# Reordered queues of the first tiles, and DMA transposes of normalised rows, keys and gated outputs from the third tile on, in a streaming encoder layer

### Which function is being tuned?

```python
h = rmsnorm(x, g_pre_mix)
u, zq, zf, zi, zg = split(h @ w_in)              # 1024 -> 5 x 512
y_pool = pool_mix(u)                             # trailing means over 2, 4, 8, 16 frames, per-group map
q = silu(zq); f = lb + (1 - lb) * sigmoid(zf); k = 1 - f; v = zi
o = recurrence(q, k, v, log f)                   # S <- f * S + k v^T, o = q S, 4 heads of 128
y_hg = rmsnorm(o, g_hg_norm) * silu(zg)
x = x + rmsnorm(concat(y_pool, y_hg) @ w_out, g_post_mix)
h2 = rmsnorm(x, g_pre_ffn)
x = x + rmsnorm((silu(h2 @ w_gate) * (h2 @ w_up)) @ w_down, g_post_ffn)   # 1024 -> 2816 -> 1024
```

### Which lines change?

From tile 3 on, N1T, N2T, NK and TL are transposing DMAs on SyncE's queue, SBUF to SBUF. N1T and N2T transpose all 128x1024 of an `xn` buffer at once into `actT` or `actF`; NK transposes one head's 128x512 keys of the tile into `nk` (four per tile); TL transposes the 128x512 of `yhg` into `yT`. New items scale in place: N1M and N2M on VectorE, TLM on ScalarE. Tiles 0 to 2 keep the transposes on TensorE. Semaphores `tr_nk`, `tr_y` and `tr_xn` tell of the landings, and the buffers' next writers wait for them. For the first tiles the list is rearranged: g projections ahead of those of tile 2, factors of tile 2's norm ahead of GM, copies of tile 2's N1T on ScalarE, the constants' transfers in an item CL of their own, the tail of tile 0 inside the mixer of tile 1. Block loads 1 to 3 are issued later, and SyncE waits for the x of tile 1 before it asks for that of tile 2.

```diff
 def mix2(t):
-    out = [[("NK", t, 0)]]
+    dma = by_dma(("TL", t))
+    out = [] if dma else [[("NK", t, 0)]]
     for j in range(ns(t)):
         pieces = sub_pieces(t, j)
         if j > 0:
             pieces[2] = pieces[2] + [("OY", t, j - 1)]
-            pieces[4] = pieces[4] + [("TL", t, j - 1)]
-        if j + 1 < ns(t):
+            pieces[4 if not dma else 3] += [("TL", t, j - 1)]
+            if dma:
+                pieces[8] = pieces[8] + [("TLM", t, j - 1)]
+        if j + 1 < ns(t) and not dma:
             pieces[6] = pieces[6] + [("NK", t, j + 1)]
...
     for i in range(4):
-        out += [("W", 1, "q", i), ("GM", 1, i), ("N1S", 2, i)]
-    out += w_units(0, "q")
-    for i in range(4):
-        out += [("W", 1, "v", i), ("N1R", 2, i), ("N1C", 2, i), ("N1T", 2, i)]
-    out += w_units(0, "v") + w_units(2, "f") + w_units(2, "q") + [("WPT",)]
+        out += [("W", 1, "q", i), ("N1S", 2, i), ("N1R", 2, i)]
+    out += w_units(0, "q") + [("CL",)]
+    out += [("GM", 1, i) for i in range(4)]
+    out += w_units(1, "v") + w_units(0, "v") + [("N1C", 2, 0)]
+    for j in range(4):
+        out += [("N1C", 2, j + 1)] if j < 3 else []
+        out += [("N1T", 2, j)]
+    out += w_units(1, "g") + w_units(0, "g") + w_units(2, "f") + w_units(2, "q") + [("WPT",)]
...
-    v2, g2 = w_units(2, "v"), w_units(2, "g")
-    fill = [v2[0:2] + w_units(1, "g") + v2[2:4],
-            w_units(0, "g") + w_units(0, "u") + w_units(1, "u") + [("E", 1, j) for j in range(4)],
-            w_units(2, "u") + g2[0:2], g2[2:4]]
+    fill = [w_units(2, "v"), w_units(0, "u") + w_units(1, "u") + [("E", 1, j) for j in range(4)],
+            w_units(2, "u"), w_units(2, "g")]
...
+             (3, 3): [("F", 0, 0, 0), ("F", 0, 0, 1), ("FQ", 0, 0)], (3, 4): [("GB", 2, 0)], (3, 5): [("FR", 0, 0)],
+             (3, 6): [("N2S", 0, 0), ("F", 1, 0, 0), ("F", 1, 0, 1), ("FQ", 1, 0)],
+             (3, 7): [("N2C", 0, 0), ("GB", 2, 1)], (3, 8): [("N2T", 0, 0), ("FR", 1, 0)]}
...
-    out += [("F", 0, 0, 0), ("F", 0, 0, 1), ("FR", 1, 3), ("N2C", 1, 2), ("N2S", 1, 3), ("N2T", 1, 2), ("FQ", 0, 0)]
-    out += [("N2C", 1, 3), ("N2T", 1, 3), ("FR", 0, 0), ("N2S", 0, 0), ("N2C", 0, 0), ("N2T", 0, 0)]
+    out += [("N2C", 1, 2), ("FR", 1, 3), ("N2S", 1, 3), ("N2T", 1, 2), ("N2C", 1, 3), ("N2T", 1, 3)]
@@ plan_a
-        for k, hs in enumerate((26, 28, 33, 36)):
-            side.setdefault(hs * per, []).append(("N1C", t2, k))
-        for k, hs in enumerate((30, 34, 37, 43)):
-            side.setdefault(hs * per, []).append(("N1T", t2, k))
+        for j in range(4):
+            side.setdefault((26 + 3 * j) * per, []).append(("N1C", t2, j))
+            side.setdefault((27 + 3 * j) * per, []).append(("N1T", t2, j))
+            side.setdefault((33 + 3 * j) * per, []).append(("N1M", t2, j))
@@ plan_b
+        if by_dma(("TL", t1)):
+            side.setdefault(3, []).append(("TLM", t1, 3))
...
+            if by_dma(("N2T", t1, j)):
+                side.setdefault(3 * j + 7, []).append(("N2C", t1, j))
+                side.setdefault(3 * j + 8, []).append(("N2T", t1, j))
+                side.setdefault(3 * j + 14, []).append(("N2M", t1, j))
...
                 side.setdefault(at + 2, []).append(("GB", t2, j))
+                if by_dma(("NK", t2)):
+                    side.setdefault(at + 2, []).append(("NK", t2, j))
...
+def by_dma(it):
+
+    return it[0] in ("N1T", "N2T", "NK", "TL") and it[1] >= 3
@@ place_blocks
-        if 2 <= n < NSLOT:
-            free = items.index(("N1R", 1, n)) + 1
+        if 1 <= n < NSLOT:
+            free = items.index((("N1R", 1, 1), ("N1R", 1, 3), ("W", 1, "f", 3))[n - 1]) + 1
@@ tensor_program, item P
+                if by_dma(("NK", t)):
+                    for hd in range(4):
+                        q.wait_ge(tr_nk[hd], 16 * (t - 2))
@@ scalar_program
+            elif k == "TLM":
+                t, j = it[1], it[2]
+                cols = yT_p[:, 4:8, j * 128:(j + 1) * 128]
+                q.wait_ge(tr_y, 16 * (4 * (t - 3) + j + 1))
+                h.activation(cols, cols, AF.Copy, scale=ghg).then_inc(S["tl_evac"], 1)
@@ vector_program
+            elif k in ("N1M", "N2M"):
...
+                q.wait_ge(tr_xn[tr_no[tr][0]], 16 * tr_no[tr][1])
+                h.tensor_tensor(rows, rows, g8.unsqueeze(2).to_broadcast([128, 8, 128]), ALU.mult).then_inc(
+                    S["n1t_evac" if k == "N1M" else "n2t_evac"], 1)
@@ sync_program
+        q.wait_ge(ld_x[1][3], 16)
...
+            elif k == "NK" and by_dma(it):
+                t, hd = it[1], it[2]
+                q.wait_ge(S["gb_nk"], no("GB", t, hd))
+                q.wait_ge(S["p_full"], no("P", t - 1, 3, 1))
+                h.dma_start(out=nk[:, :, hd * 128:(hd + 1) * 128], in_=nkT_p[:, hd, :], transpose=True).then_inc(
+                    tr_nk[hd], 16)
+            elif k == "TL" and by_dma(it):
+                t, j = it[1], it[2]
+                q.wait_ge(S["oy_done"], no("OY", t, j))
+                q.wait_ge(S["f_full"], no("F", t - 1, 3, 1))
+                h.dma_start(out=yT_p[:, 4:8, j * 128:(j + 1) * 128], in_=yhg[:, :], transpose=True).then_inc(tr_y, 16)
+            elif by_dma(it):
...
+                h.dma_start(out=dst[:, :, j * 128:(j + 1) * 128], in_=xn[xn_of[cst_it]][:, :], transpose=True).then_inc(
+                    tr_xn[tr_no[it][0]], 16)
```

More of the change, by code:

```diff
@@ L475, in build_program @@
                 rotation["P"] += 1
-        elif k in ("A", "E", "NK", "TL", "N1T"):
-            put(5, it)
-        elif k == "N2T":
+        elif k in ("A", "E") or (k in ("NK", "TL", "N1T") and not by_dma(it)):
+            put(4 + it[2] if k == "N1T" and it[1] == 2 else 5, it)
+        elif k == "N2T" and not by_dma(it):
             put(5 if it[1] == 2 else 5 + it[2] % 2, it)
@@ L499, in build_program @@
             nx += 1
+        if by_dma(it) and it[0] in ("N1T", "N2T"):
+            slot = xn_of[(it[0][0:2] + "C",) + it[1:]]
+            tr_cnt[slot] += 1
+            tr_no[it] = (slot, tr_cnt[slot])
         if it[0] in ("N1S", "N2S", "FQ", "OS", "DQ"):
@@ L738, in tensor_program @@
                         S["fold_full"], 1)
-            elif k in ("N1T", "N2T"):
+            elif k in ("N1T", "N2T") and not by_dma(it):
                 t, j = it[1], it[2]
@@ L793, in tensor_program @@
                 ins.then_inc(S["e_full"], 1)
-            elif k == "NK":
+            elif k == "NK" and not by_dma(it):
                 t, j = it[1], it[2]
@@ L853, in tensor_program @@
                 ins.then_inc(S["q_full"], 1)
-            elif k == "TL":
+            elif k == "TL" and not by_dma(it):
                 t, j = it[1], it[2]
@@ L1082, in vector_program @@
                 h.tensor_scalar(gpf_bc[:, :], gpf_bc[:, :], RD, None, ALU.mult).then_inc(S["gain"], 1)
-            elif k in ("N1T", "N2T"):
+            elif k in ("N1M", "N2M"):
+                t, j = it[1], it[2]
+                tr = (k[0:2] + "T", t, j)
+                rows = (actT_of(t) if k == "N1M" else actF_of(t))[:, :, j * 128:(j + 1) * 128]
+                g8 = gpre if k == "N1M" else gffn
+                q.wait_ge(tr_xn[tr_no[tr][0]], 16 * tr_no[tr][1])
+                h.tensor_tensor(rows, rows, g8.unsqueeze(2).to_broadcast([128, 8, 128]), ALU.mult).then_inc(
+                    S["n1t_evac" if k == "N1M" else "n2t_evac"], 1)
+            elif (k == "N1T" and it[1] < 2) or (k == "N2T" and not by_dma(it)):
                 t, j = it[1], it[2]
```

62 lines of the change are left out of this document (38 added, 24 removed), and 6 rows, old and new, of the table extra.

### Where does the old version spend its time?

How to read it: one execution, slowest core, us unless ns; L and a number is a source line. 1 busy time by engine, 2 the same in 40 slices (tenths; PEclk the granted TensorE clock), 3 DMA queues, 4 the chain that set the end, 5 groups by cost and what they waited for, 6 DMA issues and landing times.

```text
span 3017.3 us, 49805 instructions; the slowest of 8 cores (3004.6 to 3017.3 us)
## 1 busy us (share of the span) xinstructions
PE 2888.5 (96%) x17200; PEld 1379.0 (46%) x17200; DVE 1571.8 (52%) x2147; ACT 1167.5 (39%) x2474; POOL 398.3 (13%) x740
## 2 busy tenths in 40 slices
PE   4678999999999999999999999999999999999997
PEld 2334444444444444444444444444444444444443
DVE  4365455544655554465555446555554655555422
ACT  3353325344352434425343442534344353433311
POOL 2121110111111011111101111110111111010100
PEclk9879999999999999999999999999999999999998
DMA  7448775453634545363454536345453634545342
GB/s 193 65 103 204 174 199 185 147 196 137 206 130 159 180 146 196 137 206 125 161 183 142 200 133 210 120 162 186 141 202 130 210 120 163 189 137 178 133 171 104
DMA packets 79054, 487.68 MB, mean 162 GB/s; under 512 B 8941, under 2 KB 9389, under 8 KB 31834
## 3 DMA queue, kind: packets, MB, share of 16 engines
q1 hardware_dynamic: 65114, 425.40, 41.3%
q0 software_dynamic: 13696, 59.10, 8.2%
HBM read 450.41 MB, written 59.34 MB: 169 GB/s over the span
## 4 chain that ended last, share of the span: by engine, by line
PE 93%; DVE 2%; DMA 2%; issue 2%; ACT 1%; POOL 0%; DVEq 0%; SPq 0%; ACTq 0%; POOLq 0%
PE psum L882 41%; PE psum L896 20%; PE psum L765 11%; PE psum L871 7%; PE psum L759 7%; PE psum L748 2%; PE psum L825 1%; PE psum L787 1%; DMA xb<-x 1%; PE psum L850 1%; DVE fb L1127 1%; PE psum L812 1%; DMA hT<-w_pool 0%; DMA ring<-w_down 0%; PE psum L861 0%
## 5 line engine op out<-in xcount | busy, mean ns | idle before, releaser
L882 PE MATMUL psum<-actF,ring 128*128 128x512 bf16 x5632 | 1291.3, 380 | 13.9 <-DVE hT_s L1207 6.7
L882 PEld LDWEIGHTS psum<-actF,ring 128*128 128x128 bf16 x5632 | 527.8, 98 | 600.7 <-issue 23.5
L896 PE MATMUL psum<-ring,hT 128*128 128x512 bf16 x2816 | 659.2, 379 | 1.0 <-DVE hT L1207 1.0
L1207 DVE TENSOR_TENSOR hT<-sgate,psum 128x512 bf16<-128x512 bf16 x352 | 241.9, 687 | 599.7 <-PE psum L882 558.8
L896 PEld LDWEIGHTS psum<-ring,hT 128*128 128x128 bf16 x2816 | 272.5, 98 | 320.2 <-issue 3.5
L1053 ACT ACTIVATE sgate<-psum 128x512 bf16<-128x512 f32 x374 | 213.2, 570 | 400.8 <-PE psum L882 400.5
L765 PE MATMUL psum<-ring,actT 128*128 128x512 bf16 x1440 | 343.3, 382 | 0.0
L1004 ACT ACTIVATE Sbf<-S 128x512 bf16<-128x512 f32 x248 | 155.3, 626 | 346.0 <-DVE S L1159 346.0
L871 PE MATMUL psum<-ring,yT 128*128 128x512 bf16 x1024 | 227.7, 383 | 8.8 <-DVE hT L1207 2.6
L1249 POOL TENSOR_SCALAR stat<-stat 128x1 f32<-128x1 f32 (+2 forms) x218 | 48.6, 223 | 1402.0 <-ACT junk L1012 888.9
L759 PE MATMUL psum<-actT,ring 128*128 128x512 bf16 x960 | 227.2, 381 | 1.5 <-DVE actT L1092 1.5
(11 more groups left out here) (170 smaller groups left out, 2356.9 us busy)
## 6 DMA issues: line engine op xcount, KB each, us to landing
ring<-wgu_s SPq DMA_DIRECT2D x165, 1024.0 KB, 6.4
ring<-win_s SPq DMA_DIRECT2D x70, 1024.0 KB, 6.7
ring<-wdn_s SPq DMA_DIRECT2D x60, 1024.0 KB, 5.8
xb<-x SPq DMA_DIRECT2D x64, 512.0 KB, 9.2
y<-xb POOLq DMA_DIRECT2D x64, 512.0 KB, 5.2
ring<-wout_s SPq DMA_DIRECT2D x30, 1024.0 KB, 5.7
ring<-wdn_s SPq DMA_DIRECT2D x30, 768.0 KB, 5.7
ring<-w_gu POOLq DMA_DIRECT2D x11, 1024.0 KB, 15.2
```

The lines of the kernel that those rows point to most:

```text
L882: ins = h.matmul(bank(it)[:, 0:T], sv[:, 0 if k == "G" else 1, kc, lo:lo + 128], actF_of(t)[:, kc, 0:T], start=(kc == 0), stop=(kc == 7))
L896: ins = h.matmul(bank(key)[0:P, :], hT_of(t)[:, fc, j * 128:j * 128 + P], sv[:, f, :], start=(fc == 0), stop=(fc == NFC - 1))
L1207: h.tensor_tensor(hT_of(t)[:, fc, 0:T], sgate[:, g % 2, 0:T], bank(it)[:, 0:T], ALU.mult).then_inc(S["u_hm"], 1)
```

### How fast was the old version?

| what | value |
|---|---|
| median of 3 runs | 3017.57 us (3016.36 to 3020.34) |
| the profiled execution | 3018.86 us, span 3017.3 us on the slowest core |
| TensorE busy | 2888.5 us (96%), x17200 matmuls |
| VectorE, ScalarE, GpSimd busy | 1571.8, 1167.5, 398.3 us |
| DMA | 487.68 MB, mean 162 GB/s |
| spans of the 8 cores | 3004.6 to 3017.3 us, granted clock 0.984 to 0.988 |

### What was predicted before the run?

TensorE was taken to bound the kernel from tile 3 on, with waits and a partly lower clock in the first 450 us. 3018.9 - 75.6 - 28.8 = 2914.5 us profiled, less 1.3: 2913 us; own range 2885 to 2935, overall 2880 to 3000.

### Faster or slower?

Change in run time: -2.9%.

The changed kernel takes 2929.64 us (median of 4, 2928.27 to 2931.53) against 3017.12 us before: a ratio of 0.9709, 95% interval 0.9692 to 0.9725, so 87.5 us less. The forecast was 2913. In some executions of this and the following kernels one half of the chip ran at a lower clock; they are left out of every ratio and time here. The profiled execution took 2931.53 us, span 2930.0 us.

The account below looks back on a forecast made before the run.

Parts of the forecast that it names:

- Half one: From tile 3 on, four kinds of transposes leave TensorE: 5.4 us per tile, 75.6 us for 14 tiles.
- The size of the DMA's part: Per tile from tile 3, transposing transfers equal 12 of 256 KB, at 4.6 us of all engines each: 55 us, hidden.
- rival 1: From tile 3, DMA engines become the bound above 7.2 us per 256 KB: +265 us, 3254 us in all; chance 0.16.
- VectorE and SyncE's queue: In the periods, in-place multiplies at the PSUM price and transfer issues at 0.32 us, even 2 us, cost 0.
- Rival 2: Transfers in SyncE's queue land behind weight loads and engines wait: half the saving lost, 38 us, 2951 us; chance 0.14.
- Half two: The rearranged start gains 28.8 us, between 10 and 50.
- (a): Start: x of tile 1 gets the DMA engines to itself, 5.7 us gained.
- (b): Start: tile 2's normalisation no longer queues behind GM on GpSimd; between 0 and 8.3 us, taken as 0.
- (c): Start: constants asked for before the v projections, so TensorE's wait for w_pool goes: 16.1 us gained.
- (d): The short tile 0 leaves the end of the start, its projection going into earlier gaps: 7.0 us gained.
- the u block: Start, late next after (c): free after tile 2's f, some 15 us of projections as cover, taken to hold.
- Rival 3: The start gives nothing, each removed wait followed by another: 2942 us; chance 0.07.

Follow-up runs that it names:

- e7: Changed kernel with each multiplication one or two items behind its transposing transfer instead of five or six: ratio 1.0037, 3028.7 us.
- e3: Changed kernel with the out projection and transposes of the short tile 0 back at the end of the start: two executions, 2935.7 and 2939.6 us.
- e9: e3 with tile 3's four first transposing transfers five steps later and three steps of cover: ratio 0.9781, 2943 to 2966 us.
- e11: e9 with two of the four g projections of tile 2 moved to the third sub-tile: ratio 0.9759, 2944 to 2947 us.
- e1: Kernel before with the DMA transposes from tile 3 on and its old start kept: ratio 0.9752, 74.8 us off 3017.1.
- e10: Kernel before with only the DMA transposes and the early constants: ratio 0.9702, two runs of 2927.6 and 2927.8 us.
- e6: Changed kernel with two of the four g projections of tile 2 moved from the last to the third sub-tile: ratio 0.9718.
- e12: Kernel before with the DMA transposes, the early constants and x of tile 1 loaded first: ratio 0.9693, median 2925.35 us.

### Why was the prediction right in its first half and too high in its second?

**Half one: its price was right.** The period was forecast at 170.6 us and is 170.63. 75.6 us were forecast for the 14 tiles; alone they gave 74.8, and the table's second and third columns, before to after, 75.9. The price hangs on the 14 tiles, not on the 14 equal periods that the prediction wrongly counted. The transposes cost TensorE what their starts said in the earlier trace rows, and nothing took their place, because TensorE's next matmuls were ready. The busy times of the earlier trace rows, which the prediction calls agreeing, do not agree: 25.0 us for 256 transposes are 0.39 us for a group of four, against 0.22 from start to start, and it was the start-to-start time that came off. In every third period stands a wait of 1.0 to 1.4 us before the out projection; the kernel before had one of 0.6 to 0.9 us there.

**The size of the DMA's part: missed by a factor of three, without effect.** I took 4.6 us of all engines per 256 KB. The share of 0.60 is 102.4 us of a period, 17.9 more than the 84.5 before; over 12 that is 1.5 us. So 86 us of room met a need of 18, and rival 1, from 7.2 us on, was far off. The row I chose, half a load of x, is a landing time, which holds waiting in a queue; for the engines' own cost the low end, worked from GB/s and share (9 / 12 = 0.75 us per 256 KB), was nearer. Landing, the other use of such rows, was well taken: the groups of the DMA view of the changed kernel

```profile
xb<-x SPq DMA_DIRECT2D x64, 512.0 KB, 6.9
actT<-xn SPq DMA_TRANSPOSE x56, 3.9
nk<-nkT SPq DMA_TRANSPOSE x56, 2.4
yT<-yhg SPq DMA_TRANSPOSE x56, 4.6
actF<-xn SPq DMA_TRANSPOSE x56, 5.6
```

have medians of 2.4 to 5.6 us, within covers of 8.5 to 12. The load of x, 9.2 us in the earlier trace rows, is at 6.9 now.

Of the two rules that the prediction set against each other neither fits as it was used there. The Trainium skill's "VectorE: DVE Perf Modes", section on the three transpose paths, has 1309 ns for a 128x128 block on the crossbar; 17.9 us for 96 blocks are 0.19 us of all engines a block, and even as the time of one transfer eight blocks would take 10.5 us where 3.9 and 5.6 were measured. The Trainium skill's "Advanced Engine Details and Errata", section X-Bar Transpose, has trn2's transposing DMAs as fast as regular ones; at the old pace the tile's 3.1 MB were 9 us of all engines, and they took twice that.

**VectorE and SyncE's queue: 0, right.** N1M takes 1218 ns and N2M 1393, against 1219 out of PSUM. SyncE spends 1.2 us on most issues, four times the 0.32 I had a row for, inside the 2 us that the prediction allowed; the longest of the periods took 3.9 us, and the fourth of tile 3, in the first gate stage, 7.0:

```profile
1481.61 1.19 SPq L1445 DMA_TRANSPOSE yT<-yhg  x1
...
1561.28 0.33 SPq L1424 DMA_DIRECT2D ring<-win_s  x1
...
312.93 7.04 SPq L1455 DMA_TRANSPOSE actT<-xn  x1
```

**Rival 2, landing too late,** did not decide the changed kernel, but its condition and price were real: e7 took the cover away and lost 99 us, more than the half of the saving that I had put on it, and e3, e9 and e11 met it in one place of the start.

**Half two: the step that failed.** 28.8 us forecast, 11.5 to 12.7 measured, near the low end of the 10 to 50 that the prediction allowed. By terms: (a) 5.7 forecast, 2.3 measured by its removal, 3.0 in the mean of the cores at the first gate group. (b) taken as 0 and not tried by itself; its wait of 8.25 us is 1.87 us in the profile of after. (c) 16.1 forecast, 12.4 measured alone; beside the DMA transposes the ratios of e1 and e10 give 15 us, with intervals wide enough for 12 as well. (d) 7.0 forecast, minus 6.2 at the first gate group. In the mean of the cores these terms give 3.0 + 13.4 - 6.2 = 10.2 us up to the first gate group; 11.3 were measured. The gravest error is (d)'s: I counted the idle time and the work that leave the tail, and priced the place where they went as empty. The gaps of the last sub-tile were gaps of a chain: the work put in them needed the same VectorE and ScalarE. Its results also held the banks that the g projections wanted, but e6 shows that freeing these wins next to nothing. The prediction's own rule, to say what is late next, was applied to (c) and not to (d); and for (c) it named the u block, where the factors of tile 2's norm on GpSimd were what came late, by 3.1 us. The slack seen ahead of the fold was no gain either: with the projections of g moved there, and tile 2's norm rearranged, e3 has its first gate group at 205.2 us, and e12, with the same terms (a) and (c) and without these moves, at 204.1.

**Rival 3, the start gives nothing,** was nearer for the start than the forecast, for another reason than the one given. Of the removed w_pool wait 3.1 us came back as a longer wait in front of tile 2's transposes; the DMA engines and chains did not eat the rest, but another edit of the start, (d), undid half of it.

### What carries over to other kernels?

Where TensorE is the bound and its next matmul is ready, a transpose moved to the DMA engines was worth its start-to-start time here. Give every such transfer a cover: twice its median landing time was enough here and half of it was not. Look for the stretch in which it meets the first, casting loads of weights. A wait removed from a start is worth what one edit alone shows on the slowest core: ask also what the engine that issues the earlier transfers is kept from. Work moved into a gap is free only if the engines that empty its banks are idle there too. Make such edits singly: here the DMA transposes with two edits of the start ran in 2925.35 us, the full set in 2929.64.

### What did the runs show of the hardware?

- A transposing DMA mostly holds its issuing queue for 1.2 us instead of 0.32, at 128x512 as at 128x1024; up to 3.9 us in the steady stretch, more in the crowded first gate stage.
- It is made of small packets: with 224 such transfers those under 512 B went from 8941 to 188141.
- 256 KB of it cost 1.5 us of all 16 engines, by the rise of their share, twice what the kernel's other transfers cost; they land in 3.9 to 5.6 us (medians).
- Beside a casting load of weights it sometimes takes 21 to 35 us to land, with the engines' share at 0.93 to 1.03 and 82 GB/s moved.
- In place on SBUF the same multiplication took 1218 ns for the rows of one norm and 1393 ns for those of the other, which starts on its transfer's landing in most cases; with the short cover both took 1225. Why is open.
